# The up pieces of the expert weights asked for by ScalarE in its own queue

## What was changed

SP no longer asks for the up pieces (t from 4 to 7) of the 31 halves that follow the first one. ScalarE asks for them in its own hardware queue: in its loop over the experts each SiLU is followed by four waits on e_used, each with the transfer into the slot that it frees. The counts waited for, the slots, the sources and the semaphores e_landed are the same as before. The eight pieces of the first half stay with SP. For the second half the four transfers stand behind the first SiLU, which waits for e_used of RING + 4 = 16; their own counts are 13 to 16.

```diff
--- before.py
+++ after.py
@@ -548,9 +548,9 @@
                     if half and t == EARLY - FIRST:
                         for lt in range(NT):
                             sp.wait_ge(s_h2w[lt], 16)
-                    if t < 8:
-                        gate_up(s + t, slot, t // 4, t % 4, e, half, 1 - half)
-                    else:
+                    if t < 4:
+                        gate_up(s + t, slot, 0, t, e, half, 1 - half)
+                    elif t >= 8:
                         down(s + t, slot, t % 4, e_down, 1 - half)
 
             for t in range(FIRST):
@@ -1097,10 +1097,28 @@
 
             act.wait_ge(e_used, RING + 4)
             silu()
-            with act.Fori(0, STEPS - 1) as r:
+            def load_up(s, e, half, ahead):
+
+                for i in range(4):
+                    slot = (FIRST + 4 + i) % RING
+                    act.wait_ge(e_used, s + 4 + i + 1)
+                    src = w_exp_up[0, ahead:NE][slice(e, e + 1) if isinstance(e, int) else bass.ds(e, 1)]\
+                        .rearrange("a (p k) f -> p (a k) f", k=KT)[:, 2 * i:2 * i + 2, (1 - half) * FH:(2 - half) * FH]
+                    act.dma_start(ring[slot][:, 0:2 * FH].rearrange("p (k f) -> p k f", f=FH), src).then_inc(e_landed[slot], 16)
+
+            def next_silu(r):
+
                 act.wait_ge(e_used, RING * r + RING + FIRST + 4)
                 act.wait_ge(e_mul, NX * r + NX)
                 silu()
+
+            load_up(FIRST, 0, 1, 0)
+            with act.Fori(0, NE - 1) as e:
+                next_silu(2 * e)
+                load_up(2 * RING * e + FIRST + RING, e, 0, 1)
+                next_silu(2 * e + 1)
+                load_up(2 * RING * e + FIRST + 2 * RING, e, 1, 1)
+            next_silu(STEPS - 2)
 
             nc.scalar.activation(small[:, 60:61], small[:, 46:47], ACT.Sqrt).then_inc(s_sqrt, 1)
```

## What the kernel has to compute

```python
def expert_choice_moe(h, w_router, w_gate, w_up, w_down):
    B, L, D = h.shape                     # D = 1024, 16 experts, EXPERT_FF = 2816
    cap = max(1, EC_CAPACITY_FACTOR * L // N_EXPERTS)
    aff = jax.nn.softmax(jnp.einsum('bld,de->ble', h, w_router).astype(jnp.float32), axis=-1)
    gate, idx = lax.top_k(jnp.swapaxes(aff, 1, 2), cap)
    xs = jax.vmap(lambda hb, ib: hb[ib])(h, idx)
    hid = jax.nn.silu(jnp.einsum('becd,edf->becf', xs, w_gate)) * jnp.einsum('becd,edf->becf', xs, w_up)
    out = jnp.einsum('becf,efd->becd', hid, w_down) * gate[..., None].astype(h.dtype)
    return jax.vmap(lambda ob, ib: jnp.zeros((L, D), ob.dtype).at[ib.reshape(-1)].add(ob.reshape(-1, D)))(out, idx)
```

## The kernel as it stood

| what | value |
|---|---|
| time, median of 3 runs | 1996.13 us (1995.8 to 1998.24) |
| span of the profiled execution | 1994.6 us |
| TensorE matmuls busy | 1951.7 us (98%) |
| VectorE / ScalarE / GpSimd busy | 23% / 12% / 14% |
| SP's hardware queue (q1) | 617.71 MB, 77.0% of 16 engines' span |
| gate and up products, L2049 | 934.2 us busy, 4.7 us idle before |
| down products, L2124 | 461.0 us busy, 0.0 us idle before |
| transfers, 700 to 1900 us | 408 to 421 GB/s in nearly every slice |

### One profiled run, no edit

One profiled execution on the slowest core, in us unless ns is written; L12 is line 12 of the kernel. 1 busy time (PEld: TensorE's weight loads), 2 busy tenths in 40 slices (PEclk: granted clock), 3 DMA queues, 4 the chain that ended last, 5 costly groups with the idle time before them and its releaser, 6 DMA issues.

```text
span 1994.6 us, 53556 instructions
## 1 busy us (share of the span) xinstructions
PE 1951.7 (98%) x24626; PEld 1612.3 (81%) x24626; DVE 454.7 (23%) x892; ACT 239.0 (12%) x426; POOL 276.2 (14%) x316
## 2 busy tenths in 40 slices
PE   8999999999987999999999999999999999999997
PEld 5888899999873667777777777887888888888885
DVE  3532431232644111102111111111102111111113
ACT  4332333122330000000000000000000000000001
POOL 3032019000311010101101010110101101010111
PEclk9999999999988999999999999999999999999999
DMA  9244542312368999999999999999999999999996
GB/s 341 84 161 143 175 128 67 102 64 85 111 248 338 416 409 418 408 419 410 419 409 408 419 408 421 410 408 418 409 418 410 419 409 408 419 408 420 410 405 241
DMA packets 149500, 649.51 MB, mean 326 GB/s; under 512 B 9980, under 2 KB 54904, under 8 KB 133064
## 3 DMA queue, kind: packets, MB, share of 16 engines
q1 hardware_dynamic: 134576, 617.71, 77.0%
q0 software_dynamic: 14688, 30.98, 5.3%
q10 hardware_dynamic: 184, 0.06, 0.0%
HBM read 633.45 MB, written 15.38 MB: 325 GB/s over the span
## 4 chain that ended last, share of the span: by engine, by line
PE 66%; DMA 2%; issue 1%; POOL 1%; DVE 0%; POOLq 0%; SPq 0%; ACT 0%; DVEq 0%
PE bank L2049 44%; PE bank L2124 21%; DMA ring<-in_w_exp_down_dram 1%; DMA acc_scratch<-out_rows,idx_scatter 1%; PE bank L2163 0%; DMA y_tile<-acc_scratch 0%; DMA x_g<-h_scratch,idx_all 0%; POOL g_q L741 0%; POOL acc_scratch L754 0%; POOL y_tile L783 0%; DVE hid_t L1587 0%; POOLq L238 0%; SPq L542 0%; POOL x_g L721 0%; POOL out_dram L791 0%
## 5 line engine op out<-in xcount | busy, mean ns | idle before, releaser
L2049 PE MATMUL bank<-ring,xs_t 128*32 128x352 f32 x12288 | 934.2, 461 | 4.7 <-DVE xs_t L1532 4.7
L2049 PEld LDWEIGHTS bank<-ring,xs_t 128*32 128x32 f32 x12288 | 683.2, 110 | 236.2 <-issue 23.9
L2124 PE MATMUL bank<-ring,hid_t 128*32 128x256 f32 x8184 | 461.0, 379 | 0.0
L2124 PEld LDWEIGHTS bank<-ring,hid_t 128*32 128x32 f32 x8184 | 398.7, 110 | 49.4
L1581 DVE TENSOR_TENSOR hid<-silu_g,bank 128x352 f32<-128x352 f32 x96 | 44.3, 517 | 769.6 <-PE bank L2049 769.6
L1096 ACT ACTIVATE silu_g<-bank 128x352 f32<-128x352 f32 x96 | 37.6, 465 | 1304.0 <-PE bank L2049 1304.0
L746 POOL TENSOR_TENSOR small<-kpow 128x2 f32<-128x2 f32 x31 | 14.2, 459 | 1172.2 <-DVE out_rows L1611 1141.1
L1587 DVE STREAM_TRANSPOSE hid_t<-hid 128x352 f32<-128x352 f32 x93 | 69.1, 795 | 354.8 <-PE bank L2124 354.8
L1723 PE MATMUL bank<-act_hi,wt_hi 128*128 128x320 f32 x448 | 138.8, 310 | 0.8 <-DVE rtmp L1390 0.8
L1723 PE MATMUL bank<-act_lo,wt_hi 128*128 128x320 f32 x448 | 138.4, 309 | 0.0
L1723 PE MATMUL bank<-act_hi,wt_lo 128*128 128x320 f32 x448 | 138.4, 309 | 0.0
(11 more groups left out here) (302 smaller groups left out, 1539.1 us busy)
## 6 DMA issues: line engine op xcount, KB each, us to landing
ring<-in_w_exp_gate_dram SPq DMA_DIRECT2D x128, 1408.0 KB, 16.5
ring<-in_w_exp_up_dram SPq DMA_DIRECT2D x128, 1408.0 KB, 16.5
ring<-in_w_exp_down_dram SPq DMA_DIRECT2D x96, 1536.0 KB, 9.3
ring<-in_w_exp_down_dram SPq DMA_DIRECT2D x32, 1024.0 KB, 15.6
raw_t<-in_w_ada_dram SPq DMA_DIRECT2D x16, 1024.0 KB, 5.3
raw_t<-in_w_in_dram SPq DMA_DIRECT2D x14, 1024.0 KB, 5.1
a_raw<-in_w_ada_dram SPq DMA_DIRECT2D x8, 1024.0 KB, 16.0
raw_t<-in_w_branch_gate_dram SPq DMA_DIRECT2D x8, 1024.0 KB, 5.6
```

The source lines that it names most:

```text
L2049: ins = mm(bank[UP_BANK[x] if up else x][c * Q:(c + 1) * Q, 0:FC], xs_t[:, x, k * Q:(k + 1) * Q], w[:, kk, c * FC:(c + 1) * FC], start=k = ...
L2124: ins = mm(bank[6 + x // 2][c * Q:(c + 1) * Q, x % 2 * DC:(x % 2 + 1) * DC], hid_t[:, f, x * Q:(x + 1) * Q], w[:, j, c * DC:(c + 1) * DC], ...
```

## Forecast, written ahead of the run

The prediction took TensorE's matmuls to bound the expert stage, so no gain; 1996.1 us plus 2.5 us of TensorE waits for late gate pieces gave about 1998.5 us, range 1995 to 2014.

## Measured

Run time stayed within half a per cent, up by 0.33%.

| kernel | median | range | runs |
|---|---|---|---|
| before | 1996.57 us | 1995.47 to 1998.44 | 7 |
| changed | 2003.28 us | 2001.28 to 2004.84 | 7 |

The ratio is 1.0033 with a 95% interval of 1.0024 to 1.0042: the change makes the kernel slower by about 6.7 us. The profiled execution has a span of 2001.4 us beside 1994.6 us before. Eighteen lines were added above the products, so L2067 and L2142 are now the gate and up products and the down products (L2049 and L2124 before), and L2181 the last down products (L2163).

A forecast was written before the change was run, and what follows sets the result against it.

The forecast's parts named there:

- a slower rate of two queues: Expert stage: two queues move bytes 1% slower, some 24 halves stretch by 0.6 us, to about 2012 us; slower 0.35.
- TensorE sets the pace of the stage: Expert stage: the chain of waits runs through TensorE's matmuls alone, 42.65 us per half expert; gain zero.
- The second half's up asks come 8 us later: Stage start: ScalarE asks after its SiLU ends at 636.98, not from 628.70 us; backlog about 22 us, rising to 27.
- the last gate piece of a half lands ever later: Expert stage: it can land 41 us after its ask; limit met after some 17 halves, then TensorE waits 2.5 us in all.
- its limit of 39.1 us: Gate piece's slot in the expert stage: 42.65 - 3.5 = 39.1 us from ask to landing before TensorE waits.
- the sum: Whole kernel: 1996.1 us plus 2.5 us of TensorE waits in the expert stage, about 1998.5 us.

## Looking back

### Why the prediction was half right

The main cause of the measured slowdown, 6.7 us, is a pause of about 8 us in the weight transfers at the start of the expert stage. The change puts the four up asks of the second half behind ScalarE's wait for its first SiLU, so that the first of them comes 12.2 us after the stage's first product instead of 4.3 us, and from 620 to 640 us the DMA engines moved 67 GB/s instead of 240. Shown from both sides: with the two queues kept and only these asks put ahead of the SiLU the kernel took 1997.58 us (ratio 0.9999 [0.9990, 1.0008]); with everything in one queue and only these asks made as late it took 2003.30 us (1.0030 [1.0021, 1.0040]), the changed kernel's own 2003.28 us.

The prediction was 1998.5 us (1995 to 2014), with 0.60 for no difference over 0.2% and 0.35 for slower. The time lay in the range, on the slower side, and the forecast rise of 2.4 us was about a third of the measured 6.7 us. That the time lay in the range is in part luck: the range reached beyond 2000 us because of a slower rate of two queues, which did not occur, not because of the end of the kernel, where half of the loss arose. Step by step:

- TensorE sets the pace of the stage and nothing can be gained. Right: where no transfer stands in the chain, a half took 42.64 us (28.40 + 14.24) after the change and 42.65 before.
- The second half's up asks come 8 us later, and the backlog of transfers is longer by that. Right in size: 637.14 instead of 628.70 us. The reason given, that the ask waits for the SiLU to end, was not quite so: it started within 0.01 us of the first SiLU instruction, and the delay is ScalarE's wait for the fourth use of a gate piece. With the late asks in one queue the gate pieces landed 7.6 us later than before at 640 to 690 us, and 7.9 us later at 1850 to 1900 us.
- In two queues the last gate piece of a half lands ever later, until it meets its limit of 39.1 us. Right in kind: it landed 38.95 to 39.01 us after its ask in the chain from about 1514 us on, and from there two halves took 1586.08 - 1500.48 = 85.60 us instead of 2 x 42.65. That is some four halves later than forecast, and worth less: from 1498.71 us (1500.48 after) to the last half's down products in the loop the stage grew by 1.8 us, where the sum had 2.5.
- The sum had no wait for the second half's up pieces. There was one: the last landed 33.56 us after its ask, and TensorE stood still for 0.9 us. The stretch from the first product to the start of the third half grew by 1.5 us (63.8 to 65.3 us); the other part of it is the clock at the start, which was lower in this execution by chance.
- The sum ended with the last half expert. This is the step that failed: it counted TensorE's waits in the loop and left out the end, where the same backlog meets another chain. The last scatter (GpSimd's indirect transfer that adds rows into DRAM), asked for at 1937.68 us, ran beside the late weight pieces and took 14.06 us instead of 10.79; then come the loads of the result tile, and only behind them the last four down pieces. The loads could start 14.7 us after that ask instead of 11.4; with half of the last gate pieces' bytes taken out just before, they started after 9.2 us. The end cost 3.2 us. With the 0.9 and 1.8 us of the two steps above it makes 5.9 us, beside 6.0 us between the changed kernel and the 1997.25 us that the kernel before took when it was timed again with the runs. What the two spans differ by beyond that is chance: the clock at the start and the stage's later beginning.
- The chance for slower rested on two queues moving bytes 1% slower. That did not occur: both kernels moved 413 GB/s between 1000 and 1900 us. (Its price was also added up wrongly: 24 x 0.6 us on 1996.1 us is 2010.5 us, not 2012.)

The deeper error is to have added TensorE's waits as the cost. The runs fit another account: a pause that isn't made good leaves the transfers' last byte late, and where TensorE waits is only the place in which the lateness shows. In the changed kernel it was 2.7 us of waits in the stage and 3.2 us behind it; with the same late asks in one queue, where no piece overtakes another, no wait in the stage and 6.3 us behind it; with the first ask 16.7 us later than before instead of 8, again none in the stage and 15.5 us behind it. So only 1 to 2 us of a pause were absorbed, not the 20 us that the distance from landing to use seemed to leave. Taking two pieces' bytes, 7 us of transfers, out of the changed kernel right after the pause brought it to 1997.30 us (0.9998 [0.9989, 1.0006]); taking the same number of bytes out at 1895 us brought it to 1998.53 us (1.0006 [0.9994, 1.0017]).

The Trainium skill, "DMA: Bandwidth & Descriptors", section "Issuing engines are not separate DMA queues", says that transfers started by different engines run on the same 16 engines and interleave, so that a second issuer saves only the time of issuing. The runs agree: two queues with early asks gave 0.9999 of the time before, at the same 413 GB/s.

Not tried: the end without the wait of the last four down pieces for the result tile. That this wait hands the lateness on is read from the chains, not shown by taking it away.

### What to carry to other kernels

Where weight transfers run at one steady rate for the whole stage (408 to 421 GB/s here), a late first ask can set the end almost one for one, even if each piece lands 20 us before its use: asks 8 us later cost 6 us here, and asks 17 us later 15.5 us. When asks move to another engine, look at what that engine waits for just before the first of them. Follow a backlog to the last transfer of the kernel and price it there, and don't stop at the last wait of the busiest engine. All the other up asks stand behind a SiLU too and cost nothing that shows, since that SiLU waits for an earlier count than they do (24 against 25 to 28 for the third half); only the four of the second half stood behind a later one (16 against 13 to 16).

### What the runs showed of the hardware

While both had work, the two queues were served packet for packet, not byte for byte. Transfers of the changed kernel, 655 to 673 us (packets, MB, share):

```profile
q1 hardware_dynamic: 567, 3.95, 53.6%
...
q10 hardware_dynamic: 568, 3.02, 41.0%
```

By bytes it is not even: SP's queue, with down pieces in it, moved 3.95 MB / 567 = 7.0 KB a packet, ScalarE's 3.02 MB / 568 = 5.3 KB. From 650 to 660 us, where SP's queue still had more of the down pieces, it was 237 packets with 2.70 MB against 231 with 1.21 MB. The four up pieces of the second half thus had less than half of the rate while the down pieces were on their way, and the last of them landed 33.56 us after its ask. The Trainium skill, "DMA: Bandwidth & Descriptors", section "Queues, rings and completion order", states that each DMA engine takes turns between queues by packets, and the trace agrees.

An ask itself was slower in the kernels with more queued ahead of it in its own queue. Asks for up pieces, 1100 to 1143 us (ns, least, median, most), before, with pieces landing after some 16 us:

```profile
L535 SPq DMA_DIRECT2D ring<-in_w_exp_up_dram x4: 372/373/373, 1100.5 to 1139.6; - x4
```

with late asks in one queue, landing after 23 to 24 us:

```profile
L535 SPq DMA_DIRECT2D ring<-in_w_exp_up_dram x4: 2428/2694/4161, 1101.2 to 1140.3; - x4
```

and with later asks still, landing after 24 to 30 us (medians of the kinds):

```profile
L535 SPq DMA_DIRECT2D ring<-in_w_exp_up_dram x5: 373/4790/7281, 1096.3 to 1138.9; - x5
```

In that last kernel landings no longer rose along the stage (gate pieces 30.0 us at 640 to 690 us and 30.1 us at 1850 to 1900 us), so part of the delay had moved from the queue into SP's asks. It isn't the time to landing as such: in the changed kernel gate pieces landed after 29.4 us in the same window, with the up pieces in the other queue, and SP's asks for them took 0.37 to 0.38 us. How many bytes or packets a queue takes before this happens was not measured.
